# One product of the Mamba-2 state update moves from GpSimd to VectorE in the mixer loop

### What is the reference?

```python
xd = (x * dt[..., None]).reshape(bsz, nc, q, g, r, p)
a_cum = jnp.cumsum(da, axis=2)
...
cb = jnp.einsum('bclgn,bcsgn->bclsg', cc, bc)
y_diag = jnp.einsum('bclsg,bclsgr,bcsgrp->bclgrp', cb, decay, xd)
decay_s = jnp.exp(a_cum[:, :, -1:] - a_cum)
states = jnp.einsum('bcsgn,bcsgr,bcsgrp->bcgrpn', bc, decay_s, xd)
chunk_decay = jnp.exp(a_cum[:, :, -1])

def step(h, inp):
    st, dec = inp
    return dec[..., None, None] * h + st, h
```

### What does the change do?

`decay_x` leaves GpSimd's program. VectorE gets the same product, with the same waits and the same buffer, behind the taps of the round's first unit and ahead of `decay_input` for the next chunk. TensorE waits for VectorE's semaphore in place of GpSimd's.

```diff
-    def decay_x(c):
-        if c == 0:
-            e.wait_ge(s.v_da, 3)
-        else:
-            e.wait_ge(s.p_st, 2 * c)
-        e.tensor_tensor(out=heads(b.xdd[:]), in0=heads(b.x_tok[:, c, :]),
-                        in1=b.dtd[:, c * 16:(c + 1) * 16].unsqueeze(2).to_broadcast([128, 16, 64]),
-                        op=ALU.mult).then_inc(s.l_xdd, 1)
-
...
         if 1 <= t < NCH:
             decay_state(t)
-        if 0 <= t < NCH:
-            decay_x(t)
         if 0 <= t < NCH:
             norm_tail(t)
...
     def to_state(c, g):
         bank = place("st", 2 * c + g)
-        e.wait_ge(s.l_xdd, c + 1)
+        e.wait_ge(s.v_xdd, c + 1)
...
+    def x_times_decay(c):
+        if c == 0:
+            e.wait_ge(s.v_da, 3)
+        else:
+            e.wait_ge(s.p_st, 2 * c)
+        mul(b.xdd[:].rearrange("p (h q) -> p h q", h=16), b.x_tok[:, c, :].rearrange("p (h q) -> p h q", h=16),
+            bc3(b.dtd[:, c * 16:(c + 1) * 16], 16, 64), s.v_xdd)
+
...
         if f < NCH:
             weights_in_chunk(f)
         taps(ks[0])
+        if 0 <= t < NCH:
+            x_times_decay(t)
         if f + 1 < NCH:
             decay_input(f + 1)
         if 1 <= t < NCH:
```

More of the change, by code:

```diff
@@ L329, in __init__ @@
         self.v_rhi, self.p_seg, self.a_exp = sem("v_rhi"), sem("p_seg"), sem("a_exp")
-        self.p_cb, self.v_cbm, self.v_xd, self.l_xdd, self.v_mb = sem("p_cb"), sem("v_cbm"), sem("v_xd"), sem("l_xdd"), sem("v_mb")
+        self.p_cb, self.v_cbm, self.v_xd, self.v_xdd, self.v_mb = sem("p_cb"), sem("v_cbm"), sem("v_xd"), sem("v_xdd"), sem("v_mb")
         self.p_z, self.a_zs, self.p_y1, self.p_y2 = sem("p_z"), sem("a_zs"), sem("p_y1"), sem("p_y2")
```

### What did one profiled run look like?

One profiled execution on the slowest core, in us unless ns is written; L12 is line 12 of the kernel. 1 busy time (PEld: TensorE's weight loads), 2 busy tenths in 40 slices (PEclk: granted clock), 3 DMA queues, 4 the chain that ended last, 5 costly groups with the idle time before them and its releaser, 6 DMA issues.

```text
span 1255.2 us, 18934 instructions; the slowest of 8 cores (1237.4 to 1255.2 us)
## 1 busy us (share of the span) xinstructions
PE 1064.3 (85%) x6210; PEld 505.6 (40%) x6210; DVE 735.0 (59%) x851; ACT 563.7 (45%) x979; POOL 248.4 (20%) x307
## 2 busy tenths in 40 slices
PE   3587771779797979797699995999999999999997
PEld 1243331334343434343244442444444444444443
DVE  3546676577777867673198953565555655522222
ACT  4535445355566565644322234555555555321111
POOL 3410000232333231410066511111111111000000
PEclk9788995899989999998688997999999999999999
DMA  8552100210110110107689833334333343134431
GB/s 220 132 84 35 17 1 3 44 26 2 26 18 9 26 18 9 27 1 175 206 274 296 268 125 87 52 51 67 60 51 51 53 69 57 51 108 120 115 101 55
DMA packets 38117, 100.13 MB, mean 80 GB/s; under 512 B 5863, under 2 KB 7895, under 8 KB 37735
## 3 DMA queue, kind: packets, MB, share of 16 engines
q1 hardware_dynamic: 22327, 67.96, 17.3%
q0 software_dynamic: 15696, 30.97, 15.0%
HBM read 103.40 MB, written 26.92 MB: 104 GB/s over the span
## 4 chain that ended last, share of the span: by engine, by line
PE 65%; DVE 11%; ACT 10%; issue 6%; DMA 5%; POOL 1%; SPq 1%; ACTq 0%; DVEq 0%; POOLq 0%
PE Fa L853 3%; PE Fb L853 3%; DVE p2acca L1575 3%; DVE p2accb L1575 3%; PE Fd L853 3%; PE Fe L853 3%; PE Fh L853 3%; PE Fc L853 3%; PE Ff L853 3%; PE Fg L853 3%; PE Rd L853 3%; PE Rb L853 2%; PE p4bc L1137 2%; PE p4bb L1137 2%; PE p4ba L1137 2%
## 5 line engine op out<-in xcount | busy, mean ns | idle before, releaser
L1575 DVE SCALAR_TENSOR_TENSOR p5acca<-p5rawa,c_cwf,p5acca 128x512 f32<-128x512 f32 x60 | 45.1, 751 | 54.9 <-ACT p5acca L1243 51.8
L1575 DVE SCALAR_TENSOR_TENSOR p5accc<-p5rawc,c_cwf,p5accc 128x512 f32<-128x512 f32 x58 | 43.6, 751 | 43.7 <-ACT p5accc L1243 40.3
L1575 DVE SCALAR_TENSOR_TENSOR p5accb<-p5rawb,c_cwf,p5accb 128x512 f32<-128x512 f32 x58 | 43.6, 751 | 41.0 <-ACT p5accb L1243 37.9
L1575 DVE SCALAR_TENSOR_TENSOR p2acca<-p2rawa,c_cwx,p2acca 128x2048 f32<-128x2048 f32 x18 | 42.3, 2351 | 24.7 <-ACT p2acca L1243 23.5
L1575 DVE SCALAR_TENSOR_TENSOR p2accb<-p2rawb,c_cwx,p2accb 128x2048 f32<-128x2048 f32 x18 | 42.3, 2351 | 18.9 <-ACT p2accb L1243 17.6
L996 PE MATMUL SG<-Rhi,lst_b 128*128 128x512 bf16 x64 | 21.1, 414 | 34.8 <-ACT Mbb L1243 19.4
L1243 ACT ACT_TABLE_LOAD x33 | 42.3, 1283 | 14.4 <-DMA p1xa<-xp 6.0
L695 POOL TENSOR_SCALAR rs<-ss 128x2 f32<-128x2 f32 (+1 forms) x17 | 7.0, 414 | 209.5 <-ACT yn L1243 209.4
L1243 ACT ACTIVATE p6ja<-p6ya 128x1024 bf16<-128x1024 f32 (+1 forms) x9 | 9.5, 1057 | 72.5 <-DVE p6ya L1572 72.5
L750 POOL TENSOR_TENSOR xdd<-x_tok,dtd 128x1024 bf16<-128x1024 bf16 x16 | 38.6, 2413 | 0.4 <-DVE dtd L1569 0.4
L1243 ACT ACTIVATE p6jb<-p6yb 128x1024 bf16<-128x1024 f32 x8 | 8.5, 1057 | 66.5 <-DVE p6yb L1572 66.5
(11 more groups left out here) (758 smaller groups left out, 2751.2 us busy)
## 6 DMA issues: line engine op xcount, KB each, us to landing
wd<-w_down_t POOLq DMA_DIRECT2D x22, 256.0 KB, 5.4
ssm_s<-oba SPq DMA_DIRECT2D x8, 512.0 KB, 5.2
ssm_s<-obb SPq DMA_DIRECT2D x8, 512.0 KB, 5.2
y_p<-p6oa SPq DMA_DIRECT2D x8, 512.0 KB, 3.5
y_p<-p6ob SPq DMA_DIRECT2D x8, 512.0 KB, 3.6
p4xa<-xp SPq DMA_DIRECT2D x6, 512.0 KB, 6.1
x_d<-p4ya SPq DMA_DIRECT2D x6, 512.0 KB, 4.3
p6xa<-x_d SPq DMA_DIRECT2D x6, 512.0 KB, 4.9
```

The costliest lines, as they stand in the source:

```text
L1575: e.scalar_tensor_tensor(out=out, in0=in0, scalar=scalar, in1=in1, op0=ALU.mult, op1=op1).then_inc(sem, 1)
```

### How long did it take before?

| | before |
|---|---|
| time, median of 3 | 1262.01 us (1260.48 to 1263.96) |
| the profiled execution's own time | 1256.5 us |
| its span, slowest core | 1255.2 us (cores 1237.4 to 1255.2) |
| busy PE / DVE / ACT / POOL | 1064.3 / 735.0 / 563.7 / 248.4 us |
| `xdd` on POOL (L750) | x16, 38.6 us, mean 2413 ns |
| `hT` times decay on POOL (L743) | x15, 30.0 us, mean 1998 ns |
| `xdt` on DVE (L1569) | x16, 32.8 us, mean 2052 ns |

### What did the forecast say?

No engine alone was taken to bound a loop round, but a chain over ScalarE, GpSimd and VectorE for which TensorE waits; -9 us from copies and +3 us for VectorE's product gave -6 us, so 1256 us, 1250 to 1264 in 8 of 10 cases.

### Did it help?

The kernel now needs 1.1% less time.

| | before | after |
|---|---|---|
| median | 1262.21 us | 1248.13 us |
| ratio of after to before | | 0.9894, 95% interval 0.9879 to 0.9909 |
| the profiled execution's own time | 1256.5 us | 1249.56 us |
| first to last `hT` product in the loop, median of 8 cores | 289.2 us | 277.0 us |

What follows compares the result with a forecast made beforehand.

Steps and rivals of the forecast that it cites:

- the gain of the held copies: Loop rounds with a slow edge copy: about 1.4 us each reaches TensorE, six, perhaps seven rounds, about -9 us.
- the loss of 3 us: VectorE's added product: about 0.7 us in each of three memset rounds, some 0.2 us in five or six others.
- Main cause: Copy before the gate product: without xdd on GpSimd it ends 1.7 us sooner, about 1.4 us passing to TensorE.
- `xdt` would not become shorter: VectorE's xdt stays long, held back by the state's product, 2.04 us on GpSimd, which stays.
- A round without a held copy has nothing to win: Rounds without a slow copy only lose: about 0.7 us in three memset rounds, some 0.2 us in five or six.
- the forecast's 0.7 us: Memset rounds: the added product delays the gated output, losing about 0.7 us in each of three.
- the 0.48: Slack in us held by the two waits at the gated output in memset rounds, set against the 1.21 us product.

### Why was the prediction wrong in size?

The forecast was 1256 us: 9 us won because an edge copy on VectorE (two columns from one unit of the short convolution to the next) no longer waits for GpSimd's product, 3 us lost by VectorE's added product. The kernel took 1248.13 us against 1262.21, 0.9894 (0.9879 to 0.9909). The direction and the mechanism held, and the gain of the held copies was sized well. The step that failed is the loss of 3 us in the rounds of the mixer loop without a held copy. The sum counted what VectorE gets there, but not what it is freed of: in two of these rounds GpSimd's product had also held VectorE's product of decay weights and scores (by 0.63 and 0.25 us), and a third gained 1.79 us by a shift in time. Together the rounds without a held copy gained 1.9 us. A rise of TensorE's clock in one round, worth 1.7 us, stood in no term.

**Main cause: GpSimd's product held up a two-column copy.** Right. A product of `x` with a decay on GpSimd held VectorE's copy for 1.86 us where it takes 0.16 alone; behind the copy stood the gate product, then ScalarE's tap and z gates, then TensorE. Three numbers show it. With the product left on GpSimd and only the copy replaced by a memset, which isn't held up, the six rounds with a held copy came out 10.5 us shorter; the move of the product had given 10.2 us in them. With the product done on GpSimd a second time, into a buffer that nobody reads, beside VectorE's own, the copy took 1.86 us again, and five of these rounds lost 1.25 to 1.35 us each; of the 12.2 us that the whole loop had won, 10.1 were lost. And with the product moved, five of the six rounds gained 1.25, 1.25, 1.35, 1.50 and 1.61 us, and the sixth 1.26 to 1.56 beside what its clock gave. That is 8.2 to 8.5 us, where the forecast said 9.

**`xdt` would not become shorter.** Right: 2052 ns before, 1977 after. `xdt`, the product of `x` and `dt` on VectorE, is held by the other GpSimd product, that of the state, which stayed. In one round after, it slipped in ahead and the copy was held by the state's product in its place:

```profile
433.93 1.21 DVE L1558 TENSOR_TENSOR xdt<-x_tok,dt_tok 128x1024 bf16<-128x1024 bf16 x1
433.95 2.95 POOL L743 TENSOR_TENSOR hT<-hT,dec_all 128x1024 f32<-128x1024 f32 x1 [2.52 <-ACT hTb L1232]
435.06 1.87 DVE L1709 COPY ub<-ua 128x2 f32<-128x2 f32 x1
```

The sum is what counts: 1.21 and 1.87 us there, 2.59 and 1.86 us in the same round before.

**VectorE's added product costs 3 us in the rounds without a held copy.** Wrong. The forecast charged three rounds whose edge columns are a memset 0.7 us each and five others 0.2 each. Two of the memset rounds lost 0.09 and 0.21 us (the third gained, see below), and five rounds, which run at lower clock before and after, became 0.4 us shorter in sum, less than one of them differs between cores. Leaving the product out of the kernel after made the nine rounds at full clock 1.5 us shorter, 0.09 to 0.21 us each, those with a held copy before too. Over the whole loop it made 2.8 us, near the forecast's 3, but 1.3 of these lie in the rounds at lower clock and can't be told from the clock. What failed is that nothing was set against the price. In round 7 VectorE's product of decay weights and scores was held by GpSimd's product before, and is not after. Before and after:

```profile
369.51 1.86 DVE L1569 TENSOR_TENSOR Mbb<-Mbb,CBm 128x2048 bf16<-128x2048 bf16 x1 [0.37 <-ACT Mbb L1243]
```

```profile
360.74 1.23 DVE L1558 TENSOR_TENSOR Mbb<-Mbb,CBm 128x2048 bf16<-128x2048 bf16 x1 [0.36 <-ACT Mbb L1232]
```

These 0.63 us are why the round lost 0.09 us only. With GpSimd's product put back beside VectorE's own, the weights' product took 1.86 us again and the round was 0.73 us longer than before; round 14 was 0.82 us longer. So the forecast's 0.7 us is about right for the added product while GpSimd's stays; what its leaving frees in the same rounds was missing. Round 14, timed from ScalarE's tap on, has the same to a smaller degree. Before:

```profile
512.58 0.72 ACT L1243 ACTIVATE acca<-ua,c_cws 128x512 f32<-128x512 f32 x1
512.86 1.48 DVE L1569 TENSOR_TENSOR Mba<-Mba,CBm 128x2048 bf16<-128x2048 bf16 x1 [0.75 <-ACT Mba L1243]
...
517.51 0.68 DVE L1569 TENSOR_TENSOR t<-Rc,dec_all 128x512 f32<-128x512 f32 x1
```

After:

```profile
497.67 0.71 ACT L1232 ACTIVATE acca<-ua,c_cws 128x512 f32<-128x512 f32 x1
497.94 1.23 DVE L1558 TENSOR_TENSOR Mba<-Mba,CBm 128x2048 bf16<-128x2048 bf16 x1 [0.60 <-ACT Mba L1232]
...
500.60 1.22 DVE L1558 TENSOR_TENSOR xdd<-x_tok,dtd 128x1024 bf16<-128x1024 bf16 x1
501.74 1.22 DVE L1558 TENSOR_TENSOR Rhi<-tri_b,da_p 128x2048 bf16<-128x2048 bf16 x1
...
503.47 0.68 DVE L1558 TENSOR_TENSOR t<-Rc,dec_all 128x512 f32<-128x512 f32 x1
504.07 0.68 DVE L1558 TENSOR_TENSOR ycat_sc<-Rd,accb 128x512 bf16<-128x512 f32 x1
504.67 1.21 DVE L1561 TENSOR_TENSOR t<-Y,t 128x1024 f32<-128x1024 f32 x1
```

The gated output's first product starts 6.78 us behind the tap before (at 519.36) and 7.00 after: 0.22 us later. Three things lie between that and 0.7. The product takes 1.14 us from start to start, not 1.21, since neighbours overlap. The weights' product (`Mba`) is 0.25 us shorter without GpSimd beside it. And the slack was 0.65 us, not the 0.48 that the idle times in brackets add up to. Before, the starts from the second state product to `ycat` and on to the gated output were 0.92 and 0.93 us apart (517.51, 518.43, 519.36). After, with VectorE never idle, they are 0.60 and 0.60. So 1.14 - 0.25 - 0.65 = 0.24 us.

**A round without a held copy has nothing to win.** Wrong for round 2, which has a memset and gained 1.79 us; the forecast had counted it as a loss of 0.7. Before:

```profile
257.86 1.04 ACT L1243 ACTIVATE hTb<-hT 128x1024 bf16<-128x1024 f32 x1
258.17 3.33 DVE L1575 SCALAR_TENSOR_TENSOR accb<-ub,c_cws,accb 128x512 f32<-128x512 f32 x2
259.06 1.90 POOL L743 TENSOR_TENSOR hT<-hT,dec_all 128x1024 f32<-128x1024 f32 x1 [1.44 <-ACT hTb L1243]
...
265.16 0.72 ACT L1243 ACTIVATE acca<-ua,c_cws 128x512 f32<-128x512 f32 x1 [1.89 <-DVE ua L1569]
```

After:

```profile
254.56 1.60 DVE L1564 SCALAR_TENSOR_TENSOR accb<-ub,c_cws,accb 128x512 f32<-128x512 f32 x2
254.80 1.04 ACT L1232 ACTIVATE hTb<-hT 128x1024 bf16<-128x1024 f32 x1
255.99 1.93 POOL L743 TENSOR_TENSOR hT<-hT,dec_all 128x1024 f32<-128x1024 f32 x1 [1.40 <-ACT hTb L1232]
```

Before, the pair of taps (two multiply-adds of the short convolution on VectorE) took 3.33 us: its second tap fell in with the state's product and lost 1.7 us. Then `xdt` was late too, fell in with GpSimd's other product and ended 1.07 us behind it, and ScalarE waited 1.89 us. After, the pair begins 1.43 us ahead of the state's product, before it was 0.89, and is free. The state's product comes that much later because VectorE's added product, one round earlier, delayed the gated output that it follows. With the product on both engines the round took 20.00 us, with only the copy replaced by a memset 21.55. And with the product left on GpSimd but started behind the decay weights, where it held a pair of taps one round earlier for 1.45 us, it took 20.06 us. So this gain comes from a delay on VectorE, a shift of half a microsecond, and not from the freed GpSimd. The forecast had no term for such a shift: these 1.8 us, like those of the clock below, helped its direction by luck.

**The clock.** Not in the forecast. Round 13 took 22.21 us before, at granted clock 0.92 on all eight cores, and 18.97 after at 1.00 on all eight. The windows of that round, before and after (busy time of each engine, then the clock):

```profile
486.21:508.48 22.27, 19.53 (x139) 9.42 (x137) 17.52 (x21) 12.86 (x20) 6.76 (x6) 0.92 0.09 14
```

```profile
474.59:493.57 18.98, 17.56 (x138) 8.76 (x136) 16.71 (x22) 12.75 (x20) 3.92 (x6) 1.00 0.12 16
```

With the product on both engines seven cores ran this round at clock 1.00 in 20.23 us, and one at 0.92 in 21.91, so the clock costs 1.68 us there. Of the other 1.56 us of the 3.24 the held copy is 1.26 (from 18.97 to 20.23). The last 0.30 (22.21 against 21.91 at the same clock) is counted with it here, though no run shows what it is. The drop shows where TensorE had waited 1.53 us for the z gate; its next eight matmuls took this long:

```profile
495.56 3.46 PE L853 MATMUL Ra<-xnT,wrbc 128*128 128x512 bf16 x8 [1.53 <-ACT zs L1243]
```

In rounds 4 and 10 the same eight take 1.89 us. After the change that wait is at most 0.65 us on all eight cores. But rounds 2, 4, 8, 10 and 11 before had the same wait at clock 0.99 or 1.00, so the wait alone does not bring the drop; what else does stays open.

The sum, by rounds: held copies 8.5, round 2 1.8, clock of round 13 1.7, rounds 7 and 14 together -0.3, the five rounds at lower clock 0.4; in all 12.1 of the 12.2 us. For the same parts the forecast had 9, -0.7, nothing, -1.4 and -1.

### What carries over to other kernels?

When an instruction of two columns takes as long as the big product of GpSimd beside it, look at what stands behind it. The price of an overlap is paid there, and work taken off GpSimd can be worth more than its own time on VectorE. Price added work by start-to-start distances in the round that receives it, against the distances of the same instructions back to back, and not by the idle times in brackets alone. In a woven loop a shift of half a microsecond can free or hold another pair of instructions; where two engines exclude each other, list every pair of their instructions that overlap or nearly do.

### What did the runs show of the hardware?

VectorE and GpSimd don't share the time in such a pair; one waits for the whole of the other's instruction. `xdt` beside the state's product took 2.77 us and ended 1.07 us behind it, and a two-column copy took 1.86 us beside a product of 2.87, and 0.15 us when that product was gone. The page SBUF — State Buffer of the Trainium skill, section SBUF: two separate sides, says that the pair of ports common to both engines is an exclusive lock, held for the whole instruction by whoever starts first, and that on VectorE it concerns instructions in a 2-port mode, and those with two SBUF inputs when GpSimd's own reads SBUF, as it does here. By that rule the copy, the taps, `xdt` and the weights' product should be held, and a memset and a product with an input in PSUM should not; the traces agree in each: beside GpSimd's product 1.86 us for the copy (0.16 alone), 3.05 for a pair of taps (1.60) and up to 1.86 for the weights' product (1.23), but 0.06 for the memset and 0.68 for the gate product, where the copy would have stood.

The two engines took turns: in round 10 with the product on both, the state's product, `xdt`, GpSimd's second product and the copy ended in that order, at 423.25, 424.33, 426.09 and 426.12 us. The waiting is counted in the recorded time of the waiting instruction, and not as idle time in front of it. Thus GpSimd's product reads 1.9 us alone and 2.9 us behind `xdt`, and no view of waits names the pair.
